# Third sweep of a hybrid encoder block: two transposes moved from TensorE to DMA

## The edit

Both transposes become transposing DMAs issued by ScalarE's queue, from row tiles in SBUF to `cboT` and `n2T`. The DMA doesn't reverse positions, so branch B's product stays reversed in PSUM and VectorE reads it backwards. norm2_g is multiplied in by rows, on VectorE alone, for all four rows. `cboT` gets a second buffer; silu rows lie in the tile of the h rows (`n2r`, for the first tile `cb0`). The convolution rows are loaded and waited for one by one. The squares of h move into the next tile's first blocks, LayerNorm steps and scaling are put at other blocks, and all eight banks rotate.

```diff
-LN_A = ({4: 0, 5: 1, 6: 2, 7: 3}, {2: 0, 3: 1, 5: 2, 6: 3})
-LN_B = ({5: 0, 6: 1, 7: 2, 8: 3}, {3: 0, 4: 1, 6: 2, 8: 3})
+LN_A = ({4: 0, 5: 1, 6: 2, 7: 3}, {3: 0, 4: 1, 5: 2, 6: 3})
+LN_B = ({5: 0, 6: 1, 7: 2, 8: 3}, {4: 0, 5: 1, 6: 2, 8: 3})
...
-            P.rotate(("ga", k, ob), 6)
+            P.rotate(("ga", k, ob), 8)
...
-                    e.wait_ge(cb_ok, 4 * (k + 2))
-                    load_cvo(e, k + 2)
-                e.wait_ge(ns2_d, 2 * (k + 1))
-                e.wait_ge(ns2_a, 2 * (k + 1))
+                    for j in range(4):
+                        e.wait_ge(cb_ok, 4 * (k + 1) + j + 1)
+                        load_cvo(e, k + 2, j)
+                e.wait_ge(ns2_d, 4 * (k + 1))
...
+            def silu_turn(k, j):
+                rows = n2r if k else cb0
+                e.wait_ge(ln2_ok, 4 * k + j + 1)
+                if k >= 2:
+                    e.wait_ge(t2_ld, 64 * (k - 1))
+                e.activation(out=rows[:, j * D:(j + 1) * D], in_=cvo[:, j, :], func=AF.Silu).then_inc(cb_ok, 1)
+                e.wait_ge(cb_ok, 4 * k + j + 1)
+                if j == 0:
...
+                    else:
+                        b, u = P[("yb", k - 2, 7)]
+                        e.wait_ge(full[b], u)
+                e.dma_start_transpose(out=cboT[k % 2][:, :, j * 128:(j + 1) * 128],
+                                      in_=rows[:, j * D:(j + 1) * D]).then_inc(ct_ld[k % 2], 16)
...
-            def scale2(k, j):
...
-            def evac2(k, kb):
...
+            def turn2(k, j):
+                e.wait_ge(ns2_d, 4 * k + j + 1)
...
+                e.dma_start_transpose(out=n2T[:, :, j * 128:(j + 1) * 128], in_=n2r[:, j * D:(j + 1) * D]).then_inc(t2_ld, 16)
...
                     if k >= 1:
                         if ob < 2:
-                            scale2(k - 1, 2 * ob + 1)
+                            square2(k - 1, 2 * ob)
+                            square2(k - 1, 2 * ob + 1)
                         if 3 <= ob <= 6:
-                            evac2(k - 1, 2 * ob - 6)
-                            evac2(k - 1, 2 * ob - 5)
...
+                            turn2(k - 1, ob - 3)
                 for j in range(4):
-                    square2(k, j)
+                    if k + 1 < NK:
+                        silu_turn(k + 1, j)
+                    else:
+                        square2(k, j)
...
-                e.tensor_tensor(out=gbt[ob % 2][:], in0=pbs[b][:], in1=gbt[ob % 2][:], op=ALU.mult).then_inc(mb_ok, 1)
+                in_order = bass.AP(pbs[b], 127, [[T, 128], [128, 4], [-1, 128]])
+                gate = gbt[ob % 2][:].rearrange("p (a b) -> p a b", a=4)
+                e.tensor_tensor(out=gate, in0=in_order, in1=gate, op=ALU.mult).then_inc(mb_ok, 1)
...
             def scale2(k, j):
...
-                e.tensor_scalar(out=n2r[:, j * D:(j + 1) * D], in0=xc[:, j, :], scalar1=rstd[:, 4 + j:5 + j],
-                                scalar2=None, op0=ALU.mult).then_inc(ns2_d, 1)
+                if j == 0:
+                    e.wait_ge(rs2_ok, k + 1)
...
+                e.scalar_tensor_tensor(out=n2r[:, j * D:(j + 1) * D], in0=xc[:, j, :], scalar=rstd[:, 4 + j:5 + j],
+                                       in1=n2g_rep[:], op0=ALU.mult, op1=ALU.mult).then_inc(ns2_d, 1)
...
                     if k >= 1:
-                        if ob < 2:
-                            scale2(k - 1, 2 * ob)
+                        if ob == 1:
+                            meansq(4, sq2_ok, 4 * k, ms2_ok)
+                        if 2 <= ob <= 3:
+                            scale2(k - 1, 2 * ob - 4)
+                            scale2(k - 1, 2 * ob - 3)
...
             def yb(k, ob):
                 if ob == 0:
-                    e.wait_ge(ct_a, 4 * (k + 1))
-                    e.wait_ge(ct_d, 4 * (k + 1))
+                    e.wait_ge(ct_ld[k % 2], 64 * (k // 2 + 1))
...
-                group(("yb", k, ob), col(3, ob), lambda kb: cboT[:, kb, :])
+                group(("yb", k, ob), col(3, ob), lambda kb: cboT[k % 2][:, kb, :])
```

More of the change, by code:

```diff
@@ L54, in conv_of @@
     return c, 4 * c + sub, 32 * sub + SUB_CH[i][0], SUB_CH[i][1]
-LN_A = ({4: 0, 5: 1, 6: 2, 7: 3}, {2: 0, 3: 1, 5: 2, 6: 3})
-LN_B = ({5: 0, 6: 1, 7: 2, 8: 3}, {3: 0, 4: 1, 6: 2, 8: 3})
-LN0_A = {16 * 14 + 10: 0, 16 * 14 + 14: 1, 16 * 15 + 2: 2, 16 * 15 + 6: 3}
-LN0_B = {16 * 14 + 12: 0, 16 * 15: 1, 16 * 15 + 4: 2, 16 * 15 + 10: 3}
+LN_A = ({4: 0, 5: 1, 6: 2, 7: 3}, {3: 0, 4: 1, 5: 2, 6: 3})
+LN_B = ({5: 0, 6: 1, 7: 2, 8: 3}, {4: 0, 5: 1, 6: 2, 8: 3})
+LN0_A = {16 * 14 + 10: 0, 16 * 14 + 13: 1, 16 * 15 + 9: 2, 16 * 15 + 12: 3}
+LN0_B = {16 * 14 + 12: 0, 16 * 14 + 15: 1, 16 * 15 + 11: 2, 16 * 15 + 14: 3}
 class Banks:
@@ L90, in t1_after @@
     return (T1_LATER if k else T1_FIRST).get(s, ())
-WO_CBT = {0: 0, 2: 1, 4: 2, 6: 3}
 def plan_banks():
@@ L124, in plan_banks @@
         for ob in range(8):
-            P.rotate(("ga", k, ob), 6)
[L126 to L131, removed]
-            if ob >= 1:
[L133 to L137, removed]
+            P.rotate(("ga", k, ob), 8)
+            P.rotate(("gb", k, ob), 8)
+            P.rotate(("ya", k, ob), 8)
+            if ob >= 1:
+                P.rotate(("yb", k, ob - 1), 8)
+        P.rotate(("yb", k, 7), 8)
         for idx in range(8):
[L139 to L142, removed]
+            P.rotate(("wo", k, idx), 8)
     for k in range(NK):
@@ L147, in plan_banks @@
             P.rotate(("val", k, fb), 8)
-            if k == 0 and 3 <= fb <= 6:
-                for kb in (2 * fb - 6, 2 * fb - 5):
-                    P.rotate(("t2", NK - 1, kb), 8)
         for idx in range(8):
@@ L194, in build_nc @@
     wdn = dt_in("wdn", [2, 128, NFB * T])
-    cols_d = dt_in("cols", [128, 32 + 4 * NFB])
-    reps_d = dt_in("reps", [5, D])
+    cols_d = dt_in("cols", [128, 24 + 4 * NFB])
+    reps_d = dt_in("reps", [6, D])
     sgwT = dt_in("sgwT", [128, D])
@@ L220, in sem @@
             return es.enter_context(nc.semaphore(name))
-        ident = at("ident", [128, 128], 0, BF16); flip = at("flip", [128, 128], 256, BF16)
+        ident = at("ident", [128, 128], 0, BF16)
         ones = at("ones", [128, 128], 512, BF16)
-        cols = at("cols_s", [128, 32 + 4 * NFB], 768)
+        cols = at("cols_s", [128, 24 + 4 * NFB], 768)
         mhalf = at("mhalf", [128, 4], 1248)
@@ L235, in build_nc @@
         brep = at("brep", [128, D], 8192); fg_rep = at("fg_rep", [128, D], 8192)
-        g_rep = at("g_rep", [128, D], 12288)
+        g_rep = at("g_rep", [128, D], 10240)
         nT = [at("nT%d" % i, [128, 8, T], 16384 + 8192 * i, BF16) for i in range(2)]
@@ L263, in build_nc @@
         n2T = at("n2T", [128, 8, T], 73728, BF16)
+        cb0 = at("cb0", [128, 4096], 73728, BF16)
         gat = [at("gat%d" % i, [128, T], 90112 + 2048 * i) for i in range(2)]
@@ L267, in build_nc @@
         cvo = at("cvo", [128, 4, D], 174080)
-        cboT = at("cboT", [128, 8, T], 190464, BF16)
+        cboT = [at("cboT%d" % i, [128, 8, T], (190464, 2048)[i], BF16) for i in range(2)]
         b_rep = at("b_rep", [128, D], 198656)
-        cbr = [at("cbr%d" % i, [128, D], 202752 + 2048 * i, BF16) for i in range(2)]
+        n2g_rep = at("n2g_rep", [128, D], 202752)
         mat = [at("mat%d" % i, [128, T], 206848 + 2048 * i) for i in range(2)]
@@ L283, in build_nc @@
         n1_g = lambda kb: cols[:, kb:kb + 1]
[L284 to L287, removed]
+        sgl_g = lambda hd: cols[:, 8 + hd:9 + hd]
+        sgl_b = lambda hd: cols[:, 16 + hd:17 + hd]
+        ftap = lambda fb, i: cols[:, 24 + 4 * fb + i:25 + 4 * fb + i]
         pbs = [es.enter_context(nc.psum_tensor("pb%d" % i, [128, T], F32)) for i in range(8)]
@@ L301, in build_nc @@
         brp_ld = sem("brp_ld")
+        n2g_ld = sem("n2g_ld")
         fg_ld = sem("fg_ld")
@@ L314, in build_nc @@
         xc_ld = sem("xc_ld")
-        cvo_ld = sem("cvo_ld")
+        cvo_ld = [sem("cvo_ld%d" % j) for j in range(4)]
         h_st = sem("h_st")
@@ L346, in build_nc @@
         cb_ok = sem("cb_ok")
-        ct_a = sem("ct_a"); ct_d = sem("ct_d")
+        ct_ld = [sem("ct_ld%d" % i) for i in range(2)]
         ga_ok = sem("ga_ok"); gb_ok = sem("gb_ok")
@@ L352, in build_nc @@
         sq2_ok = sem("sq2_ok"); ms2_ok = sem("ms2_ok"); rs2_ok = sem("rs2_ok")
-        ns2_d = sem("ns2_d"); ns2_a = sem("ns2_a")
-        n2_a = sem("n2_a")
+        ns2_d = sem("ns2_d")
+        t2_ld = sem("t2_ld")
         gA_ok = sem("gA_ok"); gB_ok = sem("gB_ok")
@@ L380, in cvo_pieces @@
                     p += n
-        CVO_N = [len(list(cvo_pieces(k))) for k in range(NK)]
-        CVO_SUM = [16 * sum(CVO_N[:k + 1]) for k in range(NK)]
+        CVO_SUM = {(k, j): 16 * sum(1 for k2 in range(k + 1) for piece in cvo_pieces(k2) if piece[2] == j)
+                   for k in range(NK) for j in range(4)}
         def sp_program(e):
@@ L457, in sp_program @@
                     e.wait_ge(cv_st, 16 * 8)
-                    load_cvo(e, 0)
+                    for j in range(4):
```

(136 more changed lines are left out.)

## The program it belongs to

```python
n = rms_norm(x, norm1_g)
z_u, z_v, z_a, z_g, z_ga, z_gb = split(n @ w_in)
y_a = spatial_gating(gelu(z_u), gelu(z_v), ...) @ w_a_out
c   = depthwise_conv(z_a * sigmoid(z_g), cv_dw_w, cv_dw_b)     # 31 taps over positions
y_b = silu(layer_norm(c, cv_ln_g, cv_ln_b)) @ w_b_out
h   = x + (sigmoid(z_ga) * y_a + sigmoid(z_gb) * y_b) @ w_o
n   = rms_norm(h, norm2_g)
gate, val = split(n @ w_up)
out = rms_norm(h + (gelu(depthwise_conv(gate, 3 taps)) * val) @ w_down, final_g)
# x: (16, 4096, 1024) float32; FFN width 2816
```

## Where the time went without the edit

| | us |
|---|---|
| three timed runs | 4164.75, 4385.06, 4786.22 |
| the profiled execution's own time | 4163.6 |
| its span on the slowest core | 4162.6 |
| TensorE busy in the span | 4003.0 (96%) |
| VectorE busy | 2297.1 (55%) |
| ScalarE busy | 1547.1 (37%) |
| DMA, mean rate | 182 GB/s |

### One profiled run, no edit

How to read it: one execution, slowest core, us unless ns; L and a number is a source line. 1 busy time by engine, 2 the same in 40 slices (tenths; PEclk the granted TensorE clock), 3 DMA queues, 4 the chain that set the end, 5 groups by cost and what they waited for, 6 DMA issues and landing times.

```text
span 4162.6 us, 68993 instructions; the slowest of 8 cores (4139.2 to 4162.6 us)
## 1 busy us (share of the span) xinstructions
PE 4003.0 (96%) x23102; PEld 2159.2 (52%) x23554; DVE 2297.1 (55%) x3512; ACT 1547.1 (37%) x2693; POOL 406.0 (10%) x451
## 2 busy tenths in 40 slices
PE   5999999899899999999999999999999999999998
PEld 2444444445444444444444565555555666655554
DVE  1322267777565555655554665555555666555555
ACT  3444355665334343443333332222222333222222
POOL 1101033333210001000000000000000000000000
PEclk9999999999999999999999999999999999999999
DMA  8788788786647456565566755556556555555552
GB/s 175 184 177 182 144 230 257 238 247 216 203 117 161 118 139 166 132 146 128 139 162 141 227 198 197 192 194 210 196 191 208 199 189 195 189 203 193 200 187 97
DMA packets 283409, 756.29 MB, mean 182 GB/s; under 512 B 97458, under 2 KB 179378, under 8 KB 233726
## 3 DMA queue, kind: packets, MB, share of 16 engines
q1 hardware_dynamic: 248302, 546.99, 42.3%
q0 software_dynamic: 32464, 188.08, 19.0%
q10 hardware_dynamic: 2304, 16.78, 1.1%
HBM read 620.36 MB, written 196.20 MB: 196 GB/s over the span
## 4 chain that ended last, share of the span: by engine, by line
PE 79%; DMA 7%; SPq 5%; DVE 5%; issue 3%; ACT 1%; POOL 0%; DVEq 0%; ACTq 0%; POOLq 0%
PE pb L1255 58%; PE pb L1427 15%; PE pb L1384 4%; SPq L561 3%; DMA cvs<-stage 2%; DMA cvo<-cvs 2%; SPq L411 2%; DMA xa<-x 1%; PE pb L1248 1%; DVE stage L1035 1%; DMA nT<-nTs 1%; PE pb L1337 1%; DVE c L1173 0%; DVE act L1161 0%; PE pb L1297 0%
## 5 line engine op out<-in xcount | busy, mean ns | idle before, releaser
L1255 PE MATMUL pb<-n2w,ring 128*128 128x257 bf16 (+1 forms) x8293 | 1229.3, 307 | 13.0 <-DVE act L1161 4.6
L1255 PEld LDWEIGHTS pb<-n2w,ring 128*128 128x128 bf16 x8448 | 819.2, 97 | 419.1 <-issue 5.3
L1427 PE MATMUL pb<-ring,act 128*128 128x512 bf16 x2757 | 606.4, 379 | 3.1
L904 ACT ACTIVATE gs<-pb 128x257 f32<-128x257 f32 x352 | 136.1, 387 | 1060.9 <-PE pb L1255 1052.1
L1255 PE MATMUL pb<-nT,wc 128*128 128x512 bf16 x2006 | 464.0, 383 | 15.1 <-DVE mat L1108 12.9
L1255 PE MATMUL pb<-wag,nT 128*128 128x512 bf16 x1998 | 455.1, 383 | 12.8 <-DMA wag<-wm 7.7
L1427 PEld LDWEIGHTS pb<-ring,act 128*128 128x128 bf16 x2816 | 275.5, 98 | 332.4
L1194 DVE TENSOR_TENSOR xd<-pb,xd 128x512 f32<-128x512 f32 x128 | 88.6, 692 | 488.0 <-PE pb L1427 488.0
L1255 PEld LDWEIGHTS pb<-nT,wc 128*128 128x128 bf16 x2048 | 199.2, 99 | 245.1 <-issue 21.8
L1255 PEld LDWEIGHTS pb<-wag,nT 128*128 128x128 bf16 x2048 | 199.3, 99 | 243.4 <-issue 20.2
L1170 DVE TENSOR_SCALAR c<-gs,cols_s 128x512 f32<-128x512 f32 x352 | 191.8, 545 | 192.4 <-ACT gs L907 189.4
(11 more groups left out here) (96 smaller groups left out, 3817.9 us busy)
## 6 DMA issues: line engine op xcount, KB each, us to landing
ring<-wupb SPq DMA_DIRECT2D x176, 1024.0 KB, 6.7
ring<-wdnb SPq DMA_DIRECT2D x64, 1024.0 KB, 7.5
cvs<-stage POOLq DMA_DIRECT2D x8, 4116.0 KB, 22.5
xa<-x SPq DMA_DIRECT2D x16, 2048.0 KB, 20.4
nT<-nTs SPq DMA_DIRECT2D x32, 1024.0 KB, 9.9
toep<-tapb SPq DMA_DIRECT2D x32, 1024.0 KB, 9.2
xc<-x SPq DMA_DIRECT2D x16, 2048.0 KB, 13.0
hs<-xc POOLq DMA_DIRECT2D x16, 2048.0 KB, 13.7
```

The costliest lines, as they stand in the source:

```text
L904: e.activation(out=gs[n % 3][:, 0:HN], in_=pbs[b][:, 0:HN], func=AF.Copy).then_inc(gA_ok, 1)
L1255: op = e.matmul(pbs[b][:, 0:n], lhsT=lhs(kb), rhs=rhs(kb), start=(kb == 0), stop=(kb == 7))
L1427: op = e.matmul(pbs[b][:], lhsT=act[:, fb * T + j * 128:fb * T + (j + 1) * 128], rhs=ws[:, kk, :], start=(fb == 0), stop=(fb == NFB - 1))
```

## A guess before measuring

The prediction took TensorE, busy nearly throughout, to set the third sweep's time. 56 us of transposing passes and 12 us of waits make 68 us, 4163 to 4095; start-up loss of the new queue makes it 4100 us, range 4065 to 4190.

## On the chip

Change in run time: +1.3%.

The changed kernel is slower: 1.0134 of the time before, 95% interval 1.0107 to 1.0162. The lowest of its six runs took 4210.5 us, and the profiled execution is that run; the lowest of six runs of the kernel before took 4151.13. All comparisons here leave out runs in which one die ran at a lower clock than the other; several of both kernels did, up to 4808 us.

The account below looks back on a forecast made before the run.

Parts of the forecast that it names:

- What leaves TensorE: Third sweep: taking the 64 transposing passes of a tile off TensorE saves 3.5 us a tile, 56 us over 16 tiles.
- its own remainder: Third sweep: 73.1 us a tile less 70.1 us for the 320 matmuls that stay leaves 3.0 us, mostly transposing passes.
- The busy rows of those passes: Third sweep, TensorE: profile rows of 40.0 + 36.6 = 76.6 us, taken as a ceiling since records hold overlapping pipeline latency.
- two bounds: Transposing passes on TensorE: 48 us over 16 tiles from the remainder, and a ceiling of 76.6 us from busy rows.
- The waits that the change eases: TensorE idles 15.1 us ahead of the gate and 12.7 us ahead of the output matmuls; 12 us were counted back.
- The wait for the last merged block: TensorE's waits in the third sweep: this one was called structural and expected to stay.
- VectorE's busy time: VectorE gains about as much as it loses: four PSUM copies a tile dropped, all four h rows scaled by two-operand instruction.
- The sum: Whole kernel: 56 us of transposing passes plus 12 us of eased waits give 68 us, 4163 to 4095.
- The 5 us that it added for the start of the new queue: Start-up of the new DMA queue: some loss that turns 4095 into 4100 us.
- The price of a transposing DMA: Silu rows, priced by no row: a plain 1024 KB load lands in 7.9 us, so 256 KB rows should fit.
- the 24 us that they have: From the start of output matmuls to branch B's first group of the next tile: 112 matmuls, about 24 us.
- The way to a slower kernel: Silu transposes take 10 us each in sequence, 40 against 24; TensorE stalls 16 us in 15 tiles: 4335 us; over 2% slower 0.20.

## Review

### Why the prediction was wrong

The forecast was 4100 us, 1.5% faster, from 4065 to 4190; the kernel ran 1.34% slower (interval 1.07 to 1.62%), 4210 us in the profiled execution.

The main cause: the four transposing DMAs that bring a tile's silu rows to branch B ran beside the loads of the next tile's convolution rows, landed in 12.8 us in the median and up to 34 us, and TensorE waited 102.3 us for them (92.2 in six tiles and 10.1 in the first) on the slowest core. With nothing changed but the start of those loads, put after the transposes, landing fell to 6.0 us, the wait to 8.3 us, all of it in the first tile, and the kernel took 4107.09 us, 1.25% less than before by the ratio of runs timed together. On the slowest core of each, the third sweep then took 1128.9 us instead of 1237.1; of these 108.2 us the wait is 94.0.

Point by point:

- **What leaves TensorE: right in size, weak in its working.** The prediction took 3.5 us a tile for the 64 transposing passes, 56 us in all. With the row loads moved, tiles took 69.5 us instead of 73.1, 3.6 less. But its own remainder was 3.0 us (48 in all), from 0.219 us a matmul; runs of 256 matmuls took 55.27 us, 0.216 each, which makes the remainder 4.0. The busy rows of those passes, 76.6 us, would have been too much, as it said. The 3.5 was a choice between two bounds, and that it came so close is partly luck.
- **The waits that the change eases: right in size.** It counted 12 us back from row-by-row waits and eight PSUM banks. The wait ahead of the gate matmuls fell from 15.1 to 2.2 us. VectorE's waits for convolution rows (116.6 us, 13 times) are gone. The eight banks had no part that shows: with six in rotation and the silu rows back on TensorE the gate matmuls waited 1.8 us. The wait for the last merged block stayed, 13.1 us, and VectorE's busy time hardly moved (2297.1 to 2314.5 us), both as expected.
- **The sum: right for a kernel without the collision.** It was 68 us. With the row loads moved, the third sweep took 1128.9 us instead of the 1199.1 of before, 70.2 less. The 5 us that it added for the start of the new queue were 10.1 in the first tile of the changed kernel.
- **The price of a transposing DMA: the step that failed.** The prediction reasoned that a plain 1024 KB load lands in 7.9 us, so four 256 KB rows should fit into the 24 us that they have. They landed in 12.8 us in the median, four overlapping, and in the worst tile the last landed 58 us after the first was issued. Two things were wrong. The 24 us are the same ones in which SyncE starts 2 MB of convolution rows, just after two loads of 1 MB each, and GpSimd two stores and a weight cast; the prediction never listed what else moves then, and moving the row loads alone halved the landing. And bytes of a plain load were the wrong measure. Over the third sweep ScalarE's queue moved 32.33 MB, nearly all transposes, in 28.7% of the 16 engines' time, SyncE's queue 97.78 MB in 31.3%: 2.8 times the engine time per byte, 32.33 / 28.7 = 1.13 MB for each per cent against 3.12. With the row loads moved the factor was still 2.6, so it doesn't make the stall by itself. The packets are small: 135,184 more under 512 B, 1056 for each of 128 transposes; that their size makes the factor was not tried apart.
- **The way to a slower kernel was named.** It said: about 10 us each, one after another, 16 us of stall in 15 tiles, 4335 us. The landing was as bad as that, but the four overlap, and on the slowest core only six of the 15 tiles stalled, for 15.4 us in the mean. It had 0.20 for over 2% slower; 1.34% lies above the range of the forecast, in the band within 2% that had 0.63.
- **Two terms were left out.** A stalled TensorE came back slow: the granted clock was 0.50, the lower of its two levels (1.2 of 2.4 GHz), in 27 idle us of one tile, and 0.80 in the mean of the 8 us after, which by these two numbers is an estimated 1.6 us. And a transpose issued beside other transfers held ScalarE itself: at the start of the FFN one issue took 15.26 us with the copies of the gate blocks behind it, and the part after the third sweep grew by 16.0 us on the slowest core.

The two halves of the change differ. With the h rows alone on the DMA the kernel took 4127.47 us, 0.79% less than before: those transposes are issued one per output block, and in the sweep TensorE never waited for them. The FFN weight casts, which run in the same stretch as the silu transposes, were a lesser part: moved by themselves they left the kernel 0.68% slower than before (4189.57 us), and moved together with the row loads they gained nothing (4117.7 us).

The Trainium skill, in "Advanced Engine Details and Errata", X-Bar Transpose (TRN2), says that "TRN2 transpose DMAs are as fast as regular DMAs". The quickest transposes here landed 256 KB in 3.0 to 3.1 us, but over the third sweep the factor of 2.8 per byte speaks against it, and the measurement decides. The Trainium skill, in "DMA: Bandwidth & Descriptors", Rules for kernel authors, says that spreading DMAs over the issuing engines brings no bandwidth, since all of them run on the same 16 DMA engines. The runs agree: ScalarE's transposes went from 12.8 to 6.0 us when SyncE's loads moved away.

What stays open: whether the row loads hold up the transposes in the DMA engines, which were full (shares of 1.0 and more) at 95 to 187 GB/s, or already where they are issued, since both engines' issues stretched. The runs move both together. It is also open why some tiles stall and others don't: in a tile without a stall GpSimd's store of h was issued 17.6 us after the first transpose, in the stalled one 17.9, with the row loads beside both, and yet the second issue took 5.60 us against 12.97. That the longer FFN part comes from the last tile's h transposes beside the weight loads was read from the trace and not tried apart.

### What to carry to other kernels

Moving work from a busy engine to the DMA sets a deadline: list all that moves between the moment the data is ready and the moment it is needed, count packets and not only bytes, and ask which load the change itself starts in that stretch. A load whose consumer is half a tile away can wait for the transfer that has a deadline; one wait turned 1.3% slower into 1.25% faster. Issue a DMA that may be held up from an engine that has nothing urgent behind it: one issue held ScalarE for 13.7 us here (another engine was not tried).

### What the runs showed of the hardware

- A transposing DMA of 128 x 1024 bf16 within SBUF adds 1056 packets to the count and lands in 3.0 to 3.1 us at best; its issue holds ScalarE 1.23 to 1.25 us in the median when issued one to a block, and up to 13.7 us in the stalled tile and 15.3 us at the start of the FFN.
- Reading PSUM backwards cost VectorE next to nothing: the multiplication of 128 x 512 with a step of -1 took 691 ns in the mean in the changed kernel, 689 ns in order in the kernel before.
